# Row norms and turns by row tile, no barrier where a layer begins, another order of the early projections

**Trace summary.** The page is one execution under the profiler, slowest core; times in us unless marked ns, Lnnn a source line. Parts: engine busy times, 40 slices in busy tenths (PEclk is TensorE's granted clock), DMA queues, the critical chain, the costliest instruction groups (busy, mean ns, idle before and its releaser), DMA issues.

```text
span 1622.4 us, 19459 instructions
## 1 busy us (share of the span) xinstructions
PE 1372.0 (85%) x7575; PEld 890.3 (55%) x7575; DVE 698.7 (43%) x1381; ACT 439.7 (27%) x951; POOL 127.2 (8%) x157
## 2 busy tenths in 40 slices
PE   3999999998899489899189999999988966989970
PEld 2766765566677344444067676556666743444430
DVE  3542476764312622222537136676541253322227
ACT  2331124553212212112023211355431140221210
POOL 1000002101000010000210000030110001000001
PEclk9999988899899689999689899799999987999995
DMA  7250020311160159998623112030236004999954
GB/s 192 64 169 27 14 53 23 101 61 71 69 217 0 66 196 344 340 305 286 199 33 80 38 27 40 22 115 1 79 117 217 30 14 163 304 338 335 330 190 171
DMA packets 192156, 220.73 MB, mean 136 GB/s; under 512 B 48008, under 2 KB 164184, under 8 KB 189880
## 3 DMA queue, kind: packets, MB, share of 16 engines
q1 hardware_dynamic: 172632, 147.53, 30.4%
q0 software_dynamic: 12336, 49.82, 8.7%
q10 hardware_dynamic: 7088, 22.02, 3.6%
HBM read 187.48 MB, written 31.83 MB: 135 GB/s over the span
## 4 chain that ended last, share of the span: by engine, by line
PE 66%; DMA 13%; DVE 8%; ACT 4%; issue 3%; SPq 1%; DVEq 1%; ACTq 1%; PEldq 1%; POOL 0%; POOLq 0%; PEld 0%
PE ps L524 15%; DMA over<-in_moe_w_up 10%; PE ps L1031 8%; PE ps L960 8%; PE ps L480 7%; PE ps L1047 3%; PE ps L799 2%; PE ps L581 2%; PE ps L917 2%; SPq L2323 1%; DVE zT L2184 1%; PE ps L841 1%; PE ps L887 1%; DVE over L1565 1%; PE ps L494 1%
## 5 line engine op out<-in xcount | busy, mean ns | idle before, releaser
L1159 ACT ACTIVATE over<-ps 128x512 f32<-128x512 f32 (+11 forms) x390 | 186.5, 508 | 419.0 <-PE ps L524 138.6
L1031 PE MATMUL ps<-over 128*128 128x512 f32 x512 | 235.4, 615 | 25.0 <-DMA over<-in_moe_w_up 23.2
L524 PE MATMUL ps<-xT,wslot 128*128 128x296 f32 x960 | 249.4, 418 | 0.0
L524 PEld LDWEIGHTS ps<-xT,wslot 128*128 128x128 f32 x960 | 182.1, 193 | 55.5 <-issue 2.6
L480 PE MATMUL ps<-const,over 128*128 128x128 f32 (+4 forms) x984 | 149.1, 283 | 41.0 <-DMA over<-x_rows,fetch 10.7
L1031 PEld LDWEIGHTS ps<-over 128*128 128x128 f32 x512 | 97.8, 196 | 142.4 <-issue 114.6
L480 PEld LDWEIGHTS ps<-const,over 128*128 128x128 f32 (+4 forms) x984 | 115.0, 141 | 89.8 <-issue 37.8
L2128 DVE TENSOR_SCALAR over<-over 128x256 f32<-128x256 f32 x33 | 9.7, 294 | 273.8 <-ACT over L1457 266.3
L1544 DVE COPY over<-ps 128x512 f32<-128x512 f32 (+5 forms) x134 | 68.6, 521 | 124.3 <-PE ps L524 67.3
L1047 PE MATMUL ps<-over 128*128 128x512 f32 x256 | 115.5, 594 | 1.3 <-issue 0.7
L960 PE MATMUL ps<-mix,over 128*128 128x296 f32 x320 | 83.0, 413 | 0.0
(11 more groups left out here) (384 smaller groups left out, 1812.8 us busy)
## 6 DMA issues: line engine op xcount, KB each, us to landing
over<-in_moe_w_gate SPq DMA_DIRECT2D x33, 1024.0 KB, 9.8
over<-in_moe_w_up SPq DMA_DIRECT2D x33, 1024.0 KB, 12.2
over<-in_moe_w_down SPq DMA_DIRECT2D x33, 1024.0 KB, 6.0
y_rows<-over ACTq DMA_DIRECT2D x33, 512.0 KB, 7.2
wslot<-in_w_in SPq DMA_DIRECT2D x30, 512.0 KB, 5.1
over<-in_w_out SPq DMA_DIRECT2D x10, 512.0 KB, 6.9
y_rows<-lnr ACTq DMA_DIRECT2D x2, 2304.0 KB, 15.1
x_rows<-zT SPq DMA_DIRECT2D x2, 2048.0 KB, 6.9
```

Source lines behind the costliest of these rows:

```text
L524: i = mm(b[:, 0:HALF], wslot[:, j % NSLOT, k, :], xT[:, k, SH[h]], start=(k == 0), stop=(k == KD - 1))
L1031: i = mm(b, xgT[:, e % 2, k, :], wgu[:, e % 2, k, :], start=(k == 0), stop=(k == KD - 1))
L1159: rel(f_(dst, src, ACT.Copy), key, "A")
```

**Old kernel.**

| what | us |
|---|---|
| time, median of 3 runs (lowest, highest) | 1628.19 (1623.65, 1629.01) |
| the profiled execution's own time | 1624.2 |
| its span | 1622.4 |
| PE busy in the span | 1372.0 (85%) |
| first row statistics of the inputs on DVE | begin at 11.94 |
| first sum of fetched expert rows, layer 0 | begins at 792.65 |
| first sum of fetched expert rows, layer 1 | begins at 1584.98 |
| start of the last sum of layer 1 on DVE | 1601.98 |

**Computes.**

```python
layer_norm(x) = (x - mean) * rsqrt(var + 1e-5) * g + b          # over 1024 features, per token
x = layer_norm(concat(meta, prompt, sample), ln_in_g, ln_in_b)    # 592 tokens
for l in range(2):
    (cq, ckv, kr, gq, gk, gv, ga, gr, mu, mv, mi, mf, mo) = split(x @ w_in[l])
    y = concat(latent attention, gated linear attention, mLSTM) @ w_out[l]
         # mLSTM: uc = silu(conv(mu) + conv_b); mq, mk = uc @ w_q, uc @ w_k per head;
         # gates from mi and mf, a running maximum and decays per token
    x = layer_norm(ALPHA * x + y, ln1_g[l], ln1_b[l])
    x = layer_norm(ALPHA * x + moe(x), ln2_g[l], ln2_b[l])       # 16 experts, 2 of them for each token
return x[16:528], x[528:], and the states of both layers
```

**Patch.** The statistics, the root, the norm and the turn go by row tile: each tile has its own loads at the start, its own semaphore counts, and its turn is eight transposes into two banks. The root is ACT's `Sqrt` and DVE's reciprocal in place of `Ln` and `Exp`, and ACT norms every tile. The constants are loaded in two parts, and ACT issues the loads of the small vectors. PE projects the first half of the tokens for chunks 0 and 1 once three tiles are turned, and turns tiles 3 and 4 between. The barrier at the top of a layer is gone. Chunks 6 and 7 are projected between the `mqk` and `spread` products, and DVE waits for the two halves of the spread decays one by one. In the last norm POOL multiplies and adds the row weights for four tiles, DVE for the fifth. The semaphores of the overflow tiles are merged, which is left out here.

```diff
@@ -216,6 +216,12 @@
         def rows_of(t):
             return P if t < TT - 1 else LAST
 
+
+        ROW_LOADS = [32, 16, 16, 16, 32]
+
+        def turned_by(n, t, x):
+
+            return "D" if x == 1 and (n == 0 or t >= 3) else "A"
 
@@ -500,23 +506,24 @@
             b = group("vec", "A")
             done(tr(b[:, 0:P], vecrows[:, :], P))
 
-            def to_features(n):
-
-                wait("rows_normed", n + 1)
-                wait("odd_rows_normed", n + 1)
-                for k in range(KD):
+            def turn_rows(n, t):
+
+                wait("rows_normed", TT * n + t + 1)
+                q = rows_of(t)
+                for x in range(2):
+                    b = group(("xin", n, t, x), turned_by(n, t, x))
+                    for k in range(4):
+                        i = tr(b[:, k * P:k * P + q], tok(t, q, slice((4 * x + k) * P, (4 * x + k + 1) * P)), q)
+                    done(i)
+
+            def rows_turned(n, tiles):
+
+                for t in tiles:
                     for x in range(2):
-                        b = group(("xin", n, k, x), "DA"[k % 2])
-                        for t in ((0, 1, 2, 3), (4,))[x]:
-                            q = rows_of(t)
-                            i = tr(b[:, (t % 4) * P:(t % 4) * P + q], tok(t, q, slice(k * P, (k + 1) * P)), q)
-                        done(i)
-
-            to_features(0)
+                        drained(("xin", n, t, x))
 
             for l in range(DEPTH):
 
-                barrier(pe, "pe")
                 def project(j, h):
                     wait(f"wslot{j % NSLOT}", 16 * chunk_loads(l, j))
                     b = group(("in", l, j, h), "DA"[h] if CHUNKS[j][0] != "mu" else "A")
@@ -524,14 +531,21 @@
                         i = mm(b[:, 0:HALF], wslot[:, j % NSLOT, k, :], xT[:, k, SH[h]], start=(k == 0), stop=(k == KD - 1))
                     done(i)
 
+                for t in range(3):
+                    turn_rows(l, t)
+                rows_turned(l, (0, 1, 2))
+                project(0, 0)
+                turn_rows(l, 3)
+                project(1, 0)
+                turn_rows(l, 4)
                 wait("state_rows_loaded", 32 * (l + 1))
                 b = group(("stin", l), "D")
                 for c in range(2):
                     i = tr(b[:, c * 32:(c + 1) * 32], srow[0:32, c * P:(c + 1) * P], 32)
                 done(i)
-                for j in range(2):
-                    project(j, 0)
-                    project(j, 1)
+                rows_turned(l, (3, 4))
+                project(0, 1)
+                project(1, 1)
                 wait("wsmall_loaded", 16 * 5 * (l + 1))
                 wait("rec_zeroed", l + 1)
                 for h in range(2):
@@ -542,11 +556,12 @@
 
 
                 wait("rec_loaded", 16 * 5 * (l + 1))
+                wait("tables_loaded", 16)
                 drained(("small", l, 1))
                 for h in range(2):
                     b = group(("ga", l, h), "D")
                     done(mm(b[:, 0:HALF], wa[64:64 + GR, :], small[64:64 + GR, SH[h]], start=True, stop=True))
-                for j in range(2, EARLY):
+                for j in range(2, EARLY - 2):
                     project(j, 0)
                     project(j, 1)
                     if j == 4:
@@ -556,20 +571,30 @@
                             i = tr(b[0:NTAIL, c * P:(c + 1) * P], tail[:, c, 0:NTAIL], P)
                         done(i)
 
-                wait("conv_done", l + 1)
-                wait("wqk_loaded", 16 * 8 * (l + 1))
-                for qk in range(2):
+                def mlstm_in(qk):
                     for j in range(2):
                         for h in range(2):
                             b = group(("mqk", l, qk, j, h), "A")
                             done(mm(b[:, 0:HALF], wqk[:, qk, j, :], uc[:, j, SH[h]], start=True, stop=True))
 
+                def spread(n, j, row):
+                    for h in range(2):
+                        b = group(("spread", l, n, j, h), "A")
+                        done(mm(b[:, 0:HALF], cst("pairsel", 4)[:, j * P:(j + 1) * P], row[:, SH[h]], start=True, stop=True))
+
+                project(EARLY - 2, 0)
+                wait("conv_done", l + 1)
+                wait("wqk_loaded", 16 * 8 * (l + 1))
+                mlstm_in(0)
+                project(EARLY - 2, 1)
                 wait("rows_done", l + 1)
-                for n, row in enumerate((rowwp, rowe)):
-                    for j in range(2):
-                        for h in range(2):
-                            b = group(("spread", l, n, j, h), "A")
-                            done(mm(b[:, 0:HALF], cst("pairsel", 4)[:, j * P:(j + 1) * P], row[:, SH[h]], start=True, stop=True))
+                spread(0, 0, rowwp)
+                mlstm_in(1)
+                spread(0, 1, rowwp)
+                project(EARLY - 1, 0)
+                spread(1, 0, rowe)
+                project(EARLY - 1, 1)
+                spread(1, 1, rowe)
                 drained(("in", l, EARLY - 1, 0))
                 drained(("in", l, EARLY - 1, 1))
                 wait("gla_inputs", l + 1)
...
+            def load_vec(dst, src):
+                act.dma_start(dst, src, allow_slow_non_contiguous=True).then_inc(S("vec_loaded"), 16)
...
+            def root(n, t):
+                act.wait_ge(S("rows_var"), TT * n + t + 1)
+                sig(f_(rstd[:, t:t + 1], bnag[:, t, 1:2], ACT.Sqrt, bias=cst("epsln")), "rows_root")
+
+            def norm(n, t):
+                q = rows_of(t)
+                act.wait_ge(S("rows_shift"), TT * n + t + 1)
+                sig(f_(tok(t, q), tok(t, q), ACT.Identity, bias=shift[0:q, t:t + 1], scale=rstd[0:q, t:t + 1]), "rows_normed")
+
+            def features(n, t, g, b, l):
+                q = rows_of(t)
+                for x in range(2):
+                    if turned_by(n, t, x) == "A":
+                        key = ("xin", n, t, x)
                         full(act, key)
-                        q = slice(0, 512) if x == 0 else slice(512, T)
-                        rel(f_(xT[:, k, q], bank(key)[:, 0:q.stop - q.start], ACT.Identity, bias=col(b, l, k), scale=col(g, l, k)), key, "A")
-
-            root_of_rows(0)
-            to_features(0, "ln_in_g", "ln_in_b", 0)
+                        for k in range(4):
+                            i = f_(xT[:, 4 * x + k, t * P:t * P + q], bank(key)[:, k * P:k * P + q], ACT.Identity,
+                                   bias=col(b, l, 4 * x + k), scale=col(g, l, 4 * x + k))
+                        rel(i, key, "A")
+
+            act.wait_ge(S("const_loaded"), 16)
 
             for l in range(DEPTH):
-                barrier(act, "act")
+                gb_l = ("ln_in_g", "ln_in_b", 0) if l == 0 else ("ln2_g", "ln2_b", l - 1)
+                root(l, 0)
+                norm(l, 0)
+                root(l, 1)
+                if l == 0:
+                    norm(l, 1)
+                    copy("vec", vec[:, :], bank("vec")[:, 0:P])
+                    act.drain().then_inc(S("vec_ready"), 1)
+                    features(l, 0, *gb_l)
+                else:
+                    features(l, 0, *gb_l)
+                    norm(l, 1)
+                root(l, 2)
+                features(l, 1, *gb_l)
+                norm(l, 2)
+                root(l, 3)
+                features(l, 2, *gb_l)
+                norm(l, 3)
+                root(l, 4)
+                norm(l, 4)
                 for part in range(2):
                     copy(("in", l, part, 0), mup[:, part, CONV - 1:CONV - 1 + HALF], bank(("in", l, part, 0))[:, 0:HALF])
+                    features(l, 3 + part, *gb_l)
+                for part in range(2):
                     b = bank(("in", l, part, 1))
                     full(act, ("in", l, part, 1))
                     f_(mup[:, part, CONV - 1 + HALF:CONV - 1 + TP], b[:, 0:TP - HALF], ACT.Copy)
@@ -1261,23 +1320,30 @@
                 act.wait_ge(S("ga_cum"), l + 1)
                 f_(geb, tmp2, ACT.Exp, scale=1.0 / TAU)
                 sig(f_(gb, tmp2, ACT.Exp, scale=-1.0 / TAU), "ga_decay")
-                projected(6)
-                projected(7)
-                for qk in range(2):
-                    for j in range(2):
-                        for h in range(2):
-                            key = ("mqk", l, qk, j, h)
-                            b = bank(key)
-                            if qk:
-                                copy(key, mk[:, j, SH[h]], b[:, 0:HALF], DH ** -0.5)
-                            else:
-                                full(act, key)
-                                f_(mqm[0:64, j, 0, SH[h]], b[0:64, 0:HALF], ACT.Copy)
-                                rel(f_(mqm[64:128, j, 1, SH[h]], b[64:128, 0:HALF], ACT.Copy), key, "A")
-                for n, dst in enumerate((wpb, enmb)):
-                    for j in range(2):
-                        for h in range(2):
```

(225 more changed lines are left out.)

43 lines of the change are left out of this document (6 added, 37 removed).

**Estimate beforehand.** PE, busy for 85% of the span, was taken to set the time, with gains where it idles or waits for small work. 8.5 + 14 + 6 + 4 = 32.5 us turned 1628.2 into 1596, range 1587 to 1609.

**Outcome.** Change in run time: -1.0%.

| what | before | after |
|---|---|---|
| median, us (lowest to highest, 6 runs each) | 1629.43 (1623.65 to 1643.17) | 1612.88 (1610.23 to 1619.48) |
| ratio, with its 95% interval | | 0.9895 (0.9852 to 0.9938) |
| the profiled execution's own time | 1624.2 | 1611.67 |
| its span | 1622.4 | 1609.8 |

The change takes 16.5 us off by the medians, where 32.5 were forecast; the interval of the ratio stands for 10 to 24 us. The span can be cut at points that every kernel has: the first matmul of the small projection (`wsm`), the first sum of fetched rows on DVE, and the end. The scan is measured up to the first of the products that end its first step. Starts are those of the view by line.

A forecast was written before the change was run, and what follows sets the result against it.

The forecast's parts named there:

- The early projections: Before the scan, both layers: projections between spreads remove 3.35 us idle and 3.9 us slow matmuls; 7 per layer, 14 us.
- The start: First projection near 22 instead of 33.66, at about 2.7 us per tile; 11.5 us less 3 for turns: 8.5 us.
- Layer 1's beginning: First sum to projection, 31.8 us: DVE's 3.9 per tile saves 11, turns and lower clock return 5: 6 us.
- The end: Last norm: per-tile norms end DVE's last product near 1612.5, not 1618.5; POOL about DVE's pace; 4 us counted.
- the way to the other side: POOL's 5 us products add 15 at the end; slow PE and crowded loads take the start's gain: about 1634; slower 0.02.

**Why the forecast of 32.5 us less was twice too large.**

The main cause of what was measured is the new order of the early projections. With it undone the kernel took 1632.35 us, 19.5 more and slightly more than the kernel before (ratio 1.0026); put alone into the kernel before it took 7.6 us off (ratio 0.9952). In the traces it shortens each layer by 7.2 us: the products that wait for ACT's copies have projections between them, PE no longer idles for 3.35 us ahead of the scan, and the scan's first step takes 14.0 us instead of 17.9 (18.97 in layer 1). In the traces the parts by row tile, with the last norm, add nothing on balance: -3.5 us where layer 1 begins, +0.7 at the start and +4.2 at the end. The medians don't agree with that: by them these parts cost 4.3 us beside the old order of the projections and save 7.6 beside the new one (1620.44 to 1612.88, from two series of runs). That difference stays open.

- **The early projections, 14 us forecast: right in size, but the traces don't bear out its reason for the slow scan step.** Measured in the traces 14.4. The idle time is DVE's: its two products for the scan waited for the last of ACT's copies, and PE for them (the bracket is DVE's own wait before them).

```profile
117.57 2.69 DVE L1703 TENSOR_TENSOR over<-over 128x1184 f32<-128x1184 f32 x2 [12.52 <-ACTq L1281]
```

  In the changed kernel each of the two waits for its own half of the copies, and they run while PE projects. The forecast took the slow first scan step for a result of the idle time. But the granted clock had fallen before PE went idle, while PE did one spread (a small product of 4 rows) after the other. The windows view of before, in layer 0:

```profile
115.00:116.00 1.00, 1.00 (x4) 0.68 (x3) 0.00 (x0) 0.42 (x1) 0.00 (x0) 0.50 0.00 0
```

  In layer 1 it fell as the last spreads ended (0.94 in 906.40 to 906.83, 0.50 right after). In neither layer had PE stood idle by then. Slow matmuls cost 5.0 us in either layer, all of it in the scan step of layer 1 (18.97 us for 13.97), 1.0 of it already in the spreads of layer 0 (5.19 us for 4.18). The new order breaks up the block of small products and closes the gap at once; which of the two keeps the clock up isn't shown. The first scan step before and after has 0.77 and 1.00 of the clock:

```profile
120.40:138.30 17.90, 17.90 (x116) 12.16 (x117) 2.15 (x6) 2.26 (x6) 0.00 (x0) 0.77 0.02 3
```

```profile
117.84:131.82 13.98, 13.98 (x117) 10.04 (x117) 2.13 (x6) 2.65 (x7) 0.00 (x0) 1.00 0.16 41
```

- **The start, 8.5 us forecast: this step failed.** It put the first projection near 22 by 2.7 us per tile and took 3 us back. It began at 28.85. ACT's root of tile 0 waited until 12.66 for the constants, although its statistics were ready at 7.26 and ACT had issued its loads and loaded its table by 10.30. From there three tiles took 16.2 us, 5.4 each and not 2.7, as root, shift, norm, turn and scaling pass between three engines. DVE came to scale tiles 1 and 2 only at 25.96, after its shift for tile 4. These lines of the chain of waits after show it:

```profile
4.29 8.34 DMA const<-in_consts
12.66 0.30 ACT rstd L1230
...
20.26 1.14 ACT zT L1235
21.44 1.13 PE ps L486 x4
22.60 1.50 ACT xT L1244 x4
24.10 1.12 ACT zT L1235
25.22 0.19 ACT rstd L1230
25.44 0.16 DVE rstd L1650
25.68 0.16 DVE shift L1652
...
25.96 2.65 DVE xT L1662 x8
```

  With DVE scaling tiles 1 and 2 ahead of that shift, the first projection began at 26.84, 13.2 us after the constants (4.4 per tile), and the small projection 1.6 us earlier. After it began, 5.4 us were lost, not 3: 2.5 in the first projection (6.49 us, where the next takes 3.99), 1.4 in the turns of tiles 3 and 4, and 1.4 in waiting for the last scaling.
- **Layer 1's beginning, 6 us forecast: right in kind, too large.** From DVE's first sum to the first projection 33.3 us became 23.9, 9.4 less, not 11. From the second sum, which the forecast took for the first, 31.8 became 21.7. The forecast let DVE set the pace at 3.9 us per tile. In the changed kernel DVE's own round takes 4.9 (its sums of tiles 1 and 2 begin at 783.99 and 788.92), and from 788.86 on the chain of waits runs through ACT and PE at 5.2 per tile, since ACT scales a turned tile (2.8 to 2.9 us) before it norms the next. Then 5.9 us came back, not 5: 3.0 in the first projection (6.99 us), 1.4 in the turns of tiles 3 and 4, 1.4 in waiting for the last scaling. With PE kept busy by added transposes that projection took 4.22 us and the stretch 3.6 less. So the lower clock was about half of what came back.
- **The end, 4 us forecast: this step failed, in sign.** It let POOL multiply and add beside DVE at about DVE's pace. Alone a product of POOL takes 2.34 us, near the estimate of 2, but the two engines hold each other up: DVE's sums take up to 3.44 us for 1.28 and a 128x1 shift 1.9 for 0.16. Without POOL's products the stretch took 33.0 us, with them 41.6, and with the last norm as before 37.7. So POOL's products cost 8.6 us. The forecast named this as the way to the other side, but as an unlikely one.

Of the 19.5 us between the forecast sum and the 13.0 in the traces, the start makes 9.2, the end 8.2 and layer 1's beginning 2.5, and the early projections give 0.4 back. By the medians the kernel fell 3.5 us further than by these stretches. That is within the interval, and no cause is shown for it.

**What to carry to other kernels.**

A block of small products with an idle gap ahead of a dense stretch of PE is to be priced with the slow matmuls in and behind it: here 3.35 us of waiting went with another 5.0, and both went away together. A pipeline by tile is priced by its longest loop through all engines with each engine's program order, not by the busiest engine alone: at the start 5.4 us per tile, and 4.4 with DVE's order mended, where DVE's own operations for a tile add up to 3.2. Work given to POOL must be checked against what DVE does in the same time.

**What the runs showed of the hardware.**

- POOL's product and DVE's operations with two inputs in SBUF don't overlap: one runs to its end while the other waits. DVE's statistics (one input) took their usual 1.29 us beside a product of POOL, and the reciprocal its 0.16. The Trainium skill, in "SBUF — State Buffer", section "SBUF: two separate sides", says that DVE and GpSimd share a port pair by an exclusive lock, held for the whole instruction, also against a DVE operation with two SBUF inputs. The trace agrees: the shift from 1586.10 ends at 1587.99, 0.02 us after POOL's product. Which engine goes first can't be told from the recorded starts when they are close: DVE's sum from 1588.11 took 3.44 us, POOL's product from 1588.12 its usual 2.35.
- The granted clock fell from 1.00 to 0.50 in the kernel before while PE did the spreads (4x296 inputs) with no gap between them: 1.00 in 113.00 to 114.00, 0.50 in 115.00 to 116.00, PE busy throughout. With projections between the spreads it stayed at 1.00.
- With transposes added, PE's first projection took 5.91 us at the start, after 4.45 us without work, and 4.22 us in layer 1, after 1.49 us. In layer 1 the granted clock of the turns was 0.50 (1.2 GHz) with PE busy for 5.91 of 15.6 us, and 0.87 with 9.87 of 14.8. The Trainium skill, in "TensorE: Matmul & The Clock Gate", section "Part 1: The HAM clock gate (the 'warmup' mystery)", says that the array runs at 1.2 GHz until activity releases it to 2.4 GHz; layer 1's two runs agree with that. At the start the record of the granted clock doesn't follow: it shows 1.00 for 28.85 to 35.00, where the same 16 matmuls take 6.49 us that take 3.99 right behind:

```profile
28.85:35.00 6.15, 6.15 (x16) 4.39 (x17) 0.00 (x0) 0.00 (x0) 0.00 (x0) 1.00 0.57 106
```
